# Carrying the decayed RWKV-7 state on VectorE instead of through an identity product on TensorE

### Which function is being tuned?

```python
def step(s, inp):
    w_t, k_t, v_t, kk_t, kka_t = inp[:5]
    sa = jnp.einsum('bhvk,bhk->bhv', s, kk_t)
    s = (s * w_t[:, :, None, :] - sa[..., None] * kka_t[:, :, None, :]
         + v_t[..., None] * k_t[:, :, None, :])
    y = jnp.einsum('bhvk,bhk->bhv', s, inp[5]) if len(inp) == 6 else None
    return s, y
...
s_ctx, yc_d = _wkv_scan(s0, dec_c, k_c, vc, kkc, kka_c, rc, d == 1)
_, y_d = _wkv_scan(s_ctx, dec, k_d, v, kk, kka, r, d == 1)
```

### What was edited?

From the second step on the identity product is left out of the PSUM sum. VectorE multiplies the old state by the chunk's decay into `kept` (in a buffer that is otherwise used later), right behind the subtraction, and the scaling of the sum becomes one scalar_tensor_tensor for each direction, `state(1) * PC + kept`. The first step of each block is as before.

```diff
@@ TensorE
                             out = state(1)[H[h], d, :]
-                            if i > 0:
-                                mm(out, k("ident")[H[h], H[h]], SS[H[h], d, i - 1, :], start=d == 0, stop=False, skip_group_check=True)
-                            mm(out, KTK[d][H[h], c, :], VT[H[h], c, :], start=i == 0 and d == 0, stop=False, skip_group_check=True)
+                            mm(out, KTK[d][H[h], c, :], VT[H[h], c, :], start=d == 0, stop=False, skip_group_check=True)
@@ VectorE
+                kept = ys[:, 0:2 * C].rearrange("p (d t) -> p d t", t=C)
                 for i in range(NC):
                     w = both(order[0][i], order[1][i])
                     if i > 0:
                         dve.wait_ge(S["u_mm"], (NC - 1) * j + i)
                         step(tt(UN2[:, w, :], U2[:, w, :], state(0), ALU.subtract), S["un_dn"])
+                        if i < NC - 1:
+                            step(tt(kept, SS[:, :, i - 1, :], PC[:, w].unsqueeze(2).broadcast_to([P, 2, C]), ALU.mult))
                         between(2)
                     if i == NC - 1:
                         break
                     dve.wait_ge(S["s_mm"], (NC - 1) * j + i + 1)
-                    step(tt(SS[:, :, i, :], state(1), PC[:, w].unsqueeze(2).broadcast_to([P, 2, C]), ALU.mult), S["s_dn"])
+                    if i == 0:
+                        step(tt(SS[:, :, i, :], state(1), PC[:, w].unsqueeze(2).broadcast_to([P, 2, C]), ALU.mult), S["s_dn"])
+                    else:
+                        for d in (0, 1):
+                            at = d * NC + order[d][i]
+                            step(stt(out=SS[:, d, i, :], in0=state(1)[:, d, :], scalar=PC[:, at:at + 1], in1=kept[:, d, :],
+                                     op0=ALU.mult, op1=ALU.add), S["s_dn"] if d else None)
                     between(2)
```

### Where does the old version spend its time?

The page is one execution under the profiler, slowest core; times in us unless marked ns, Lnnn a source line. Parts: engine busy times, 40 slices in busy tenths (PEclk is TensorE's granted clock), DMA queues, the critical chain, the costliest instruction groups (busy, mean ns, idle before and its releaser), DMA issues. The chain is left out here.

```text
span 2044.5 us, 46331 instructions
## 1 busy us (share of the span) xinstructions
PE 1919.9 (94%) x20126; PEld 1163.2 (57%) x20126; DVE 608.0 (30%) x1299; ACT 485.1 (24%) x861; POOL 104.1 (5%) x136
## 2 busy tenths in 40 slices
PE   4589999999999999999589999999999999999997
PEld 1158888888888888886343444444344434443442
DVE  2036454545454545451521111111111111111111
ACT  1124343434343434341201111111111111111111
POOL 0002111111111111110000000000000000000000
PEclk9699999999999999999669999999999999999998
DMA  6922111111111111110629999999999999999995
GB/s 251 394 66 68 43 47 43 48 43 47 43 48 43 48 43 48 44 33 2 257 116 406 422 422 422 422 422 422 422 422 422 422 422 422 422 422 422 422 422 225
DMA packets 75328, 489.70 MB, mean 240 GB/s; under 512 B 9616, under 2 KB 10688, under 8 KB 21168
## 3 DMA queue, kind: packets, MB, share of 16 engines
q1 hardware_dynamic: 75056, 487.43, 59.2%
q0 software_dynamic: 128, 0.11, 0.0%
HBM read 486.46 MB, written 1.05 MB: 238 GB/s over the span
## 5 line engine op out<-in xcount | busy, mean ns | idle before, releaser
L1367 PE MATMUL PS<-raw,hgT 128*64 128x512 f32 x2120 | 471.9, 598 | 0.0
L1367 PEld LDWEIGHTS PS<-raw,hgT 128*64 128x64 f32 x2120 | 147.6, 137 | 298.1 <-issue 298.1
L1413 PE MATMUL PS<-raw,actT 128*64 128x512 f32 x1056 | 232.2, 592 | 0.0
L707 PE MATMUL PS<-raw 64*64 64x64 f32 x6144 | 190.4, 219 | 0.0
L707 PEld LDWEIGHTS PS<-raw 64*64 64x64 f32 x6144 | 183.6, 135 | 7.7 <-issue 7.7
L670 PE MATMUL PS<-arena 128*128 128x256 f32 x640 | 165.8, 397 | 10.6 <-ACT arena L514 10.6
L1413 PEld LDWEIGHTS PS<-raw,actT 128*64 128x64 f32 x1056 | 75.9, 137 | 150.7 <-issue 150.7
L1482 DVE TENSOR_SCALAR back<-cst,now 128x128 f32<-128x128 f32 x66 | 19.9, 344 | 428.4 <-PE PS L1418 428.4
L1352 PEld LDWEIGHTS PS<-take,MT 128*128 128x128 f32 x1088 | 127.3, 196 | 31.3 <-issue 26.8
L1352 PE MATMUL PS<-take,MT 128*128 128x64 f32 x1088 | 132.0, 281 | 4.4 <-DVE take L1463 4.4
L1490 DVE TENSOR_SCALAR gate_half<-PS 128x512 f32<-128x512 f32 x33 | 22.8, 692 | 369.9 <-PE PS L1367 369.9
(11 more groups left out here) (297 smaller groups left out, 2011.6 us busy)
## 6 DMA issues: line engine op xcount, KB each, us to landing
raw<-in_w_exp SPq DMA_DIRECT2D x397, 1024.0 KB, 16.1
arena<-in_w_blk SPq DMA_DIRECT2D x67, 512.0 KB, 3.6
raw<-in_w_ada SPq DMA_DIRECT2D x24, 1024.0 KB, 17.8
arena<-in_w_out SPq DMA_DIRECT2D x8, 512.0 KB, 3.5
arena<-in_lora_up SPq DMA_DIRECT2D x8, 192.0 KB, 3.9
cst<-in_consts SPq DMA_DIRECT2D x1, 1330.5 KB, 5.9
arena<-in_ctx SPq DMA_DIRECT2D x2, 512.0 KB, 7.4
xl<-in_x SPq DMA_DIRECT2D x2, 512.0 KB, 8.7
```

The lines of the kernel that those rows point to most:

```text
L707: ins = mm(out[H[h], c, :], lhsT[H[h], c, :], rhs[H[h], c, :], start=True, stop=True)
L1367: ins = mm(PS[H[h], GU + g, :], hgT[:, s, :], raw[:, s, cols], start=False, stop=s == KT - 1, skip_group_check=True)
L1413: ins = mm(PS[H[m], Y, :], aT[:, q, H[h]], raw[:, KT + q, cols], start=q == 0 and h == 0, stop=q == 3 and h == 1, skip_group_check=True)
```

### What were the times without the change?

| | before |
|---|---|
| profiled execution, its own time | 2046.28 us |
| its span | 2044.5 us |
| TensorE busy, share of span | 1919.9 us, 94% |
| VectorE busy | 608.0 us, 30% |
| ScalarE busy | 485.1 us, 24% |
| identity product, line 855 | 384 instructions, median 218 ns |
| VectorE idle ahead of line 1040 until line 863 of TensorE | 126.4 us in 49 waits |
| VectorE idle ahead of line 1035 until line 844 of TensorE | 28.5 us in 29 waits |
| line 1040 (scales the state), line 1035 (subtracts) | 56 of each, median 291 and 289 ns |

### What was expected?

TensorE was taken to bound the state steps. Seven blocks saving 5 x 0.23 - 0.6 = 0.55 us each, plus 1.4 us in block 7, gave 5.3 us; forecast 2041.2 us, range 2037.0 to 2044.0 us.

### Did it help?

Change in run time: -0.27%.

The kernel with the change takes 2040.73 us, the kernel before 2046.47 us (medians of nine runs each, 2039.96 to 2041.56 with the change and 2045.67 to 2046.83 without). The ratio is 0.9973, 95% interval 0.9963 to 0.9983: 5.7 us less. The profiled execution took 2040.65 us, with a span of 2038.8 us.

What follows compares the result with a forecast made beforehand.

Steps and rivals of the forecast that it cites:

- TensorE is the bound, and what leaves its queue leaves the time: In the state steps TensorE runs almost without waiting while VectorE idles 126.4 us ahead of the scaling; removed products shorten the time.
- Leaving out the identity product saves 0.23 us a step: On TensorE, first product to first product on line 863 shrinks from 0.51 to 0.28 us, in 48 steps, 11 us at most.
- VectorE's 0.6 us more fits into the waits of most steps: VectorE's added product and second scaling cost about 0.6 us a step, hidden in most steps behind some 1.5 us of projections.
- The second step of blocks 0 to 6 ends 0.6 us later than before: There the scaling directly follows a 2.17 us scan, so the step isn't shortened and VectorE's extra 0.6 us delays its end.
- The sum of 5.3 us: Total gain over the state steps: blocks 0 to 6 save 0.55 us each, block 7 saves 1.4 us.
- All later work has the same length: Work behind the state steps starts earlier by the whole gain, its length not depending on the change.
- The strongest way to the other side: VectorE over 1 us more a step, by GpSimd contention or slow 64-column operations, paces several steps; kernel ends near 2052 us.

### Why was the prediction right?

The kernel became 5.7 us faster, 2046.5 to 2040.7 us. The main cause is that TensorE bounds the state steps and has four products fewer in 48 of them. In the second step of each of blocks 0 to 6 VectorE sets the pace instead, and its added work takes more than half of the gain back. TensorE saves 0.28 us in each of 41 steps (five in blocks 0 to 6, six in block 7), 11.5 us; the second step of blocks 0 to 6 gets 0.87 us longer, 6.1 us. The difference is 5.4 us. The time came out close to the forecast partly by luck: the gain a step and the loss in the second step were both forecast too small.

- **TensorE is the bound, and what leaves its queue leaves the time.** Right. One step, from the product of WT with the old state (line 844) to the next one, went from 4.26 us to 3.98 us in blocks 0 to 6 (3.82 to 3.54 us in the one with fewer projections), and from 5.10 to 4.82 us in block 7. With the identity product put back in the second step of blocks 0 to 6 alone, so that VectorE lost nothing there, the kernel took 2034.25 us, 12.1 us less than before, close to the 11.5 us of the other 41 steps; its state steps show 7 x 1.35 + 1.7 = 11.1 us.
- **Leaving out the identity product saves 0.23 us a step.** The term was too small: it measured 0.28 us. It was taken up to the start of the products of BT with the subtraction's result; the projection behind them also starts 0.05 us sooner after their first one (0.33 us instead of 0.38 us).
- **VectorE's 0.6 us more fits into the waits of most steps.** Right. The two scaling operations of 64 columns took 284 ns each, estimated 270. With VectorE's part of the change alone (TensorE's instructions as before, kept made zero) the following steps kept 4.26 us (3.82 us in the one with fewer projections), and those of block 7 kept 5.10 us; the whole loss, 0.85 us a block, lay in the second step, and the kernel took 2050.9 us.
- **The second step of blocks 0 to 6 ends 0.6 us later than before.** The step was the right one, the size was off: 0.87 us. The missing part came from running beside GpSimd, which the forecast counted only as a way to the other side. The product into kept took 0.40 us, and moved the tensor_scalar behind it into a GpSimd operation, where it took 1.47 us (0.55 us before). The scan took 1.51 us instead of 2.17 us. The three come to 0.40 + 1.47 + 1.51 = 3.38 us where 0.29 + 0.55 + 2.17 = 3.01 us was reckoned. The two scalings and the gap between them add another 0.03 us. Of this 0.40 us, 0.14 us was taken up by TensorE's old delay behind the scaling (0.20 us then, 0.06 us now). With the product moved one gap earlier the tensor_scalar began ahead of GpSimd and took 0.50 us, the step was 0.19 us longer than before the change instead of 0.87 us, and the kernel took 2035.86 us.
- **The sum of 5.3 us.** It came out at 5.4 us in the state steps because the two errors cancel: the five full steps of a block gain 1.41 us instead of 1.15 us, and the second loses 0.87 us instead of 0.6 us. That they are of the same size is luck.
- **All later work has the same length.** Not exactly. From the last product on line 844 to the first of the experts the profiled executions took 77.7 us before and 76.5 us after; the start of block 0 lay 0.6 us later after the change, and the experts to the end took 0.4 us longer. In these two profiles this cancels but for 0.2 us. In a run with only VectorE's part of the change it didn't: there the blocks lost 5.9 us and the kernel 4.5 us.
- **The strongest way to the other side**, VectorE setting the pace of several steps, needed over 1 us more a step. VectorE got 0.6 us more in an undisturbed step. Beside GpSimd, in the second step of blocks 0 to 6, it did get 1.0 us more (subtraction to end of scaling 244.45 - 240.04 = 4.41 us instead of 242.83 - 239.43 = 3.40 us), but that is the only step in which TensorE waited for the scaling.

### What carries over to other kernels?

When work moves from the bounding engine to one that is mostly idle, look for the steps in which that engine is not idle: here 7 of 48 gave back more than half of the gain, and leaving those seven as they were more than doubled it. A product that needs only the last result can go into the engine's wait for something else; here moving it one gap earlier gave 4.9 us. Price an operation of VectorE by the place that it pushes the next ones to, beside GpSimd or not, and not only by its own length.

### What did the runs show of the hardware?

A VectorE operation with two operands in SBUF waited for GpSimd's running operation rather than slowing down in proportion. The 128x128 product into kept took 0.29 us alone. It took 1.06 us when issued at 244.71 us under a GpSimd operation of 244.37 to 245.63 us, and ended at 245.77 us. It took 0.75 us when issued at 243.50 us under one of 243.34 to 244.11 us, and ended at 244.25 us. Both ended 0.14 us behind GpSimd. The subtraction of the same shape, with one operand in PSUM, took its 0.29 us at 244.39 us, under the first of these two GpSimd operations. The Trainium skill, SBUF — State Buffer, section "SBUF: two separate sides", says that VectorE and GpSimd share a port pair as an exclusive lock: the one that starts first holds the pair for its whole instruction and the other blocks, where the VectorE operation is in a 2-port mode, or has two SBUF inputs and the GpSimd operation reads SBUF. These two ends agree with that, except that 0.14 us is less than the operation's own 0.29 us, so not all of it waited.

TensorE's granted clock behind block 7 came out differently in the profiles of the five kernels, whose code there is the same. The rows are for 7 us each, from about 10 to 17 us behind the last product on line 844, first of the kernel before, then of the kernel with VectorE's part alone (us from and to, length, busy of TensorE, its weight loads, VectorE, ScalarE, GpSimd, granted clock, DMA share, GB/s):

```profile
974.40:981.40 7.00, 0.00 (x0) 0.03 (x1) 4.72 (x8) 0.42 (x1) 0.00 (x0) 0.50 0.00 0
```

```profile
980.60:987.60 7.00, 0.90 (x1) 0.50 (x2) 4.81 (x14) 0.13 (x1) 0.00 (x0) 0.69 0.00 1
```

In the first row the granted clock is at the lower of its two levels, 1.2 GHz, throughout. It had been 1.00 up to 970.4 us, and 0.76 in the 4 us between, in which TensorE was busy for 2.73 us in six instructions. In the second it was 1.00 in the corresponding 4 us. In these 4 us the group norm's product on line 724 took 1.17 us in the first profile and 0.70 us in the second. From its start to VectorE's operation on line 960 it is 974.50 - 972.36 = 2.14 us in the first and 979.79 - 978.55 = 1.24 us in the second, so 0.9 us of the difference arises here:

```profile
972.36 1.17 PE L724 MATMUL PS<-raw,cst 128*128 128x256 f32 x2 [1.07 <-ACT raw L571]
...
974.50 0.42 DVE L960 TENSOR_SCALAR raw<-PS 128x256 f32<-128x256 f32 x1 [2.70 <-PE PS L725]
```

```profile
978.55 0.70 PE L724 MATMUL PS<-raw,cst 128*128 128x256 f32 x2 [1.08 <-ACT raw L571]
...
979.79 0.43 DVE L960 TENSOR_SCALAR raw<-PS 128x256 f32<-128x256 f32 x1 [1.80 <-PE PS L725]
```

With the lower clock there (the kernel before, and the one with the product moved earlier) line 844 to the first product of the experts took 77.7 and 77.4 us. With the higher one (the other three) it took 76.5, 76.0 and 75.8 us. So 1 to 2 us of a comparison may be this. There is one profile of each kernel, so whether it belongs to the kernel or to the execution stays open, and what decides at which moment the clock falls wasn't tried.
